# Depthwise convolution taps shared among three engines: GpSimd takes three of sixteen feature tiles

### Which function is being tuned?

```python
def conformer_conv(h, pw1_w, pw1_b, dw_w, dw_b, ln_g, ln_b, pw2_w, pw2_b):
    u = h @ pw1_w + pw1_b
    u = u[..., :CONV_CH] * jax.nn.sigmoid(u[..., CONV_CH:])
    u = lax.conv_general_dilated(u, dw_w[:, None, :], window_strides=(1,),
                                 padding=[(CONV_WIDTH // 2, CONV_WIDTH // 2)],      # CONV_WIDTH = 31
                                 dimension_numbers=('NWC', 'WIO', 'NWC'),
                                 feature_group_count=CONV_CH) + dw_b               # CONV_CH = 2048
    mu = jnp.mean(u, axis=-1, keepdims=True)
    var = jnp.mean(jnp.square(u - mu), axis=-1, keepdims=True)
    un = (u - mu) * lax.rsqrt(var + NORM_EPS) * ln_g + ln_b
    return jax.nn.silu(un) @ pw2_w + pw2_b
```

### Which lines change?

GpSimd computes tiles 3, 4 and 5, one after the other: a multiplication into one of two temporary halves and an addition to `cu` for each tap, and one operation with the bias for tap 0. VectorE has tiles 0 to 2, then 6 and 7, then 8 to 10. TensorE has tiles 11 to 15, and waits for GpSimd before the sums. The buffers for the two tap weight sets that fall away go with them.

```diff
-PE_F = 7
-PE_EARLY = 6
+PE_F = 5
+POOL_F = (3, 4, 5)
+DVE_F = ((0, 1, 2), (6, 7), tuple(range(8, KT - PE_F)))
...
+        POOL_MIX, POOL_CONV = 102, (2 * TAPS - 1) * len(POOL_F)
...
+        def pool_taps(pool, steps):
+
+            G, tmp = nc.gpsimd, sqj.rearrange("p (s t) -> p s t", s=2)
+            assert steps.base + steps.n == POOL_MIX, steps.base + steps.n
+            for i, f in enumerate(POOL_F):
+                pool.wait_ge(glu_ok, f // 4 + 1)
+                for t in range(TAPS):
+                    x, w_col = gpad[:, f, t:t + SEQ], dwc[:, f, t:t + 1]
+                    if t == 0:
+                        steps.inc(G.tensor_scalar(cu[:, f, :], x, w_col, col_of("dwb", f), ALU.mult, ALU.add))
+                    else:
+                        if t >= 3:
+                            pool.wait_ge(pool_s, steps.base + steps.n - 2)
+                        steps.link(G.tensor_scalar(tmp[:, t % 2, :], x, w_col, None, ALU.mult))
+                        steps.inc(G.tensor_tensor(cu[:, f, :], cu[:, f, :], tmp[:, t % 2, :], ALU.add))
+            assert steps.base + steps.n == POOL_MIX + POOL_CONV
...
                 if n == 20:
                     pool.wait_ge(mrow_st, 16 * (ADA_M + ADA_L))
+                    pool_taps(pool, steps)
                     pool.wait_ge(tap_ps, PE_F)
...
-            late_taps = [(f, t) for f in range(PE_EARLY, PE_F) for t in range(TAPS)]
             for f in range(PE_F):
                 tap_quarters(f)
-                for g, t in late_taps[11 * f:11 * f + 11]:
-                    tap_weights(g, [t])
...
-            order = iter([(f, t) for fs in (range(0, 4), range(4, KT - PE_F)) for t in range(TAPS) for f in fs])
+            order = iter([(f, t) for fs in DVE_F for t in range(TAPS) for f in fs])
...
-                    if t == TAPS - 1 and f in (3, KT - PE_F - 1):
+                    if t == TAPS - 1 and f in (DVE_F[0][-1], DVE_F[-1][-1]):
                         convolved()
...
             pe.wait_ge(conv_ok, 1)
+            pe.wait_ge(pool_s, POOL_MIX + POOL_CONV)
             column_sums(MEAN_BANK, channels, 0, True, False)
             quarters_summed(PE_F - 1).then_inc(tap_ps, 1)
             pe.wait_ge(conv_ok, 2)
-            pe.wait_ge(tap_out, 4)
+            pe.wait_ge(tap_out, 12 - (KT - PE_F))
```

More of the change, by code:

```diff
@@ L296, in build_trunk @@
             with ExitStack() as t:
-                wtap_late = sb(t, "wtap_late", [P, 4 * SEQ])
                 quarters = sb(t, "quarters", [P, 2, 4, SEQ])
@@ L312, in build_trunk @@
             taps_in = lambda x, n=TAPS: x[:, 0:n * 32].rearrange("p (t c) -> p t c", c=32)
[L313 to L316, removed]
+            wtap = [taps_in(x) for x in (flat_of(cu[:, KT - 4:KT, :]), gate[:, 0:4 * SEQ], gate[:, 4 * SEQ:8 * SEQ],
+                                         flat_of(line[:, 0:2, :]), flat_of(line[:, 2:4, :]))]
             def tap_weight(f, t):
-                if f == 0:
-                    return wtap_front[:, t, :] if t < FRONT else wtap_back[:, t - FRONT, :]
                 return wtap[f][:, t, :]
@@ L2129, in sync_rest, with pool_rest @@
             sp.wait_ge(out_done, 64)
-        def pool_rest(pool):
+        def pool_taps(pool, steps):
[13 more added lines that the diff above has]
+            assert steps.base + steps.n == POOL_MIX + POOL_CONV
+        def pool_rest(pool, steps):
             stage_end(pool, 3)
@@ L2229, in act_rest @@
                 act_split(act, m + 1, m + 1 + B_OFF, NB,
-                          (lambda c, f=n - 1: tap_weights(f, range(8 * c, min(8 * c + 8, TAPS)))) if 1 <= n <= PE_EARLY else None)
+                          (lambda c, f=n - 1: tap_weights(f, range(8 * c, min(8 * c + 8, TAPS)))) if 1 <= n <= PE_F else None)
                 act.wait_ge(pe_chunk, 4 * m + 4)
@@ L2755, in _ @@
             rwkv_pool(pool, steps, False)
-            pool_rest(pool)
+            pool_rest(pool, steps)
         @block.scalar
```

### What did one profiled run look like?

One profiled execution on the slowest core, in us unless ns is written; L12 is line 12 of the kernel. 1 busy time (PEld: TensorE's weight loads), 2 busy tenths in 40 slices (PEclk: granted clock), 3 DMA queues, 4 the chain that ended last, 5 costly groups with the idle time before them and its releaser, 6 DMA issues.

```text
span 3138.2 us, 53077 instructions
## 1 busy us (share of the span) xinstructions
PE 2977.5 (95%) x22382; PEld 2443.5 (78%) x22382; DVE 2125.2 (68%) x2609; ACT 1281.7 (41%) x1594; POOL 377.4 (12%) x534
## 2 busy tenths in 40 slices
PE   5899999887999998999999999999989999999999
PEld 2588988636778776888887888899757888888887
DVE  3577766567777875578778778669955655555554
ACT  1322221165555553344443444456443433434342
POOL 1000000003453440012222221000000000000000
PEclk9799999999999998999999999999989999999999
DMA  9986887792000033678878888655325655565653
GB/s 326 353 290 225 306 311 264 258 366 87 23 14 14 22 70 137 198 267 295 283 274 300 290 287 294 222 175 186 125 85 176 196 188 188 190 191 190 193 178 131
DMA packets 306028, 640.80 MB, mean 204 GB/s; under 512 B 19036, under 2 KB 23938, under 8 KB 303586
## 3 DMA queue, kind: packets, MB, share of 16 engines
q1 hardware_dynamic: 269280, 529.94, 50.1%
q0 software_dynamic: 28384, 94.76, 9.2%
q10 hardware_dynamic: 8128, 12.72, 1.1%
HBM read 623.81 MB, written 13.40 MB: 203 GB/s over the span
## 4 chain that ended last, share of the span: by engine, by line
PE 74%; DVE 11%; DMA 8%; issue 4%; ACT 2%; ACTq 0%; SPq 0%; DVEq 0%
PE ps L467 40%; PE ps L506 11%; PE ps L508 6%; DMA line<-in_ada_w_dram 3%; DMA raw<-in_ada_w_dram 3%; DVE line L2080 2%; PE ps L486 2%; PE ps L1786 2%; DVE split_lo L444 1%; DMA late<-in_ada_w_dram 1%; PE ps L2605 1%; PE ps L404 1%; PE ps L1947 1%; PE ps L1899 1%; DVE rw_mt L1493 1%
## 5 line engine op out<-in xcount | busy, mean ns | idle before, releaser
L444 DVE TENSOR_TENSOR split_lo<-raw,split_hi 128x2048 fp32r<-128x2048 f32 (+1 forms) x372 | 849.1, 2285 | 465.9 <-ACT split_hi L432 458.4
L432 ACT ACTIVATE split_hi<-raw 128x2048 fp32r<-128x2048 f32 x368 | 700.8, 1911 | 1076.2 <-PE ps L467 750.2
L506 PE MATMUL ps<-xa,split_hi 128*128 128x512 f32 x2048 | 722.4, 398 | 5.1 <-ACT xa L665 4.2
L508 PE MATMUL ps<-xa,split_lo 128*128 128x256 f32 x2048 | 574.2, 280 | 0.0
L506 PEld LDWEIGHTS ps<-xa,split_hi 128*128 128x128 f32 x2048 | 385.7, 188 | 99.5 <-ACT xa L665 4.5
L467 PE MATMUL ps<-split_hi,hT_hi 128*128 128x512 f32 x992 | 387.2, 390 | 0.9 <-DVE split_lo L444 0.9
L508 PEld LDWEIGHTS ps<-xa,split_lo 128*128 128x128 f32 x2048 | 387.6, 189 | 0.2
L467 PE MATMUL ps<-split_hi,hT_lo 128*128 128x512 f32 x992 | 386.0, 389 | 0.0
L467 PE MATMUL ps<-split_lo,hT_hi 128*128 128x512 f32 x992 | 386.0, 389 | 0.0
L467 PEld LDWEIGHTS ps<-split_hi,hT_hi 128*128 128x128 f32 x992 | 186.2, 188 | 41.8 <-issue 3.5
L467 PEld LDWEIGHTS ps<-split_hi,hT_lo 128*128 128x128 f32 x992 | 186.2, 188 | 39.0
(11 more groups left out here) (436 smaller groups left out, 4644.6 us busy)
## 6 DMA issues: line engine op xcount, KB each, us to landing
raw<-in_mlp_w_dram SPq DMA_DIRECT2D x256, 1024.0 KB, 5.4
raw<-in_ada_w_dram SPq DMA_DIRECT2D x64, 1024.0 KB, 9.1
raw<-in_mix_in_w_dram SPq DMA_DIRECT2D x48, 1024.0 KB, 5.8
raw<-in_conv_pw_w_dram SPq DMA_DIRECT2D x48, 1024.0 KB, 5.2
gate<-in_ada_w_dram SPq DMA_DIRECT2D x172, 256.0 KB, 5.0
line<-in_ada_w_dram POOLq DMA_DIRECT2D x171, 256.0 KB, 5.0
late<-in_ada_w_dram POOLq DMA_DIRECT2D x85, 256.0 KB, 5.0
tmpa<-in_ada_w_dram SPq DMA_DIRECT2D x84, 256.0 KB, 4.9
```

The costliest lines, as they stand in the source:

```text
L432: nc.scalar.activation(split_hi[:, c, :, 0:n], raw[:, c, :, 0:n], ACT.Copy).then_inc(hi_done, 1)
L444: nc.vector.tensor_tensor(split_lo[:, c, :, 0:n], raw[:, c, :, 0:n], split_hi[:, c, :, 0:n], ALU.subtract).then_inc(lo_done, 1)
L506: pe.matmul(ps[:, base + j, :], split_hi[:, c, kk, j * P:(j + 1) * P], both, start=(k == 0), stop=False, skip_group_check=True)
L508: mm = pe.matmul(ps[:, base + j, 0:SEQ], split_lo[:, c, kk, j * P:(j + 1) * P], xa_hi[:, k, :], start=False, stop=(k == KT - 1), skip_grou ...
```

### What were the times without the change?

| what | value |
|---|---|
| median of three runs | 3139.61 us (3136.61 to 3150.87) |
| the profiled execution, span | 3138.2 us |
| TensorE busy | 2977.5 us, 95% |
| VectorE busy | 2125.2 us, 68% |
| ScalarE busy | 1281.7 us, 41% |
| GpSimd busy | 377.4 us, 12% |

### What was expected?

TensorE's first product, with VectorE nearly full, then TensorE's own taps were taken as bounds. The 15 us from two tiles were judged lost to GpSimd's length and VectorE's slowing; 20 us more gave 3160 us, range 3130 to 3195.

### What happened to the run time?

New time over old: 1.0114, so slower.

| | before | after |
|---|---|---|
| median, us | 3143.05 (4 runs, 3136.61 to 3150.87) | 3174.74 (4 runs, 3173.88 to 3182.50) |
| ratio after/before, 95% interval | | 1.0114 (1.0091 to 1.0137) |
| span of the profiled execution, us | 3138.2 | 3173.6 |

The kernel became slower by 1.1%, some 32 to 36 us (32 by the medians, 36 by the ratio, 35 by the profiled spans). (One run of the kernel before, made beside the changed one, has joined the three of the table ahead; hence the median of 3143.05.)

The account below looks back on a forecast made before the run.

Parts of the forecast that it names:

- the mean after the taps: After TensorE's five remaining tiles, the mean was to come 5 to 20 us later than before.
- Two TensorE tiles: End of the convolution taps: removing two TensorE tiles takes 15 us off the path, at 7.3 us a tile.
- only 0.30 us to spare in a chunk: Until 2240 us, VectorE splits weights and squeezes eight taps behind each 5.8 us chunk, with 0.30 us left.
- the end of the first product: Convolution module's first product: TensorE would wait 0.8 to 1.4 us in each of 24 chunks, 20 to 34 us.
- the size of VectorE's loss: VectorE's taps and splits beside GpSimd: 0.35 to 0.5 us lost per GpSimd tap, 17 to 24% of VectorE's time.
- the length of GpSimd's work: GpSimd's 93 taps at about 2.0 us: 186 us from the first gated block, ending near 2297, if slowed up to 2320.
- TensorE's end: TensorE's five remaining tiles, delayed by its waits in the first product, would end between 2298 and 2312 us.

### Why the prediction had the direction right and the size too small

The forecast was 3160 us, 20 us more than before, with a range of 3130 to 3195 us. Measured were 3174.74 us: inside the range and on the right side, but the growth was 32 to 36 us, 1.6 to 1.8 times the forecast one. Beside the median of 3143.05 us, with the fourth run of the kernel before, 3160 us was a growth of 17 us only, and the measured one is about twice that. The forecast had the mean after the taps 5 to 20 us later, and its use came 37.0 us later: from the start of the first gating to the first use of the mean (below: the stage) the kernel before took 189.9 us and the changed one 226.9 us. Two steps of the forecast carry this miss: what a GpSimd tap costs VectorE, and how long GpSimd itself works.

**Main cause.** GpSimd's taps slowed VectorE, and VectorE's splits of the weights into high and low parts held GpSimd, while both engines worked on SBUF. Beside GpSimd, VectorE's taps took 0.62 instead of 0.40 us and a weight chunk (a split and eight taps) 7.56 instead of 5.76 us, so its last tap came 220 us after the first gating instead of 175 us, though it had one tile less. With GpSimd's taps left out and all else as changed, the kernel took 3122.77 us, and the last 56 taps of VectorE 22.26 instead of 34.88 us. With the tiles divided as before and GpSimd's work merely added, it took 3176.65 us, as slow as the changed kernel, although GpSimd was done 29 us ahead of VectorE and TensorE's sums waited 7.07 us for VectorE alone. In the changed kernel both slowed engines end within 0.6 us of each other, and TensorE, done with its own taps, stands still for 6.04 us until they do.

The Trainium skill, "GPSIMD Engine Reference", section 1 (Specifications), says that GpSimd's SBUF interfaces are shared with VectorE, with contention for VectorE's instructions in a two-port mode or with two SBUF inputs. The trace agrees: taps and splits read two SBUF tensors each, and both grew, from 0.40 to 0.62 us and from 2.29 to 2.82 us.

**What held.** Two TensorE tiles were forecast to be worth 15 us; with GpSimd's taps left out the stage was 14.4 us shorter than before. VectorE had been said to have only 0.30 us to spare in a chunk, and this idle time was gone after the change.

**What came out by luck: the end of the first product.** Forecast was that TensorE would wait 0.8 to 1.4 us in each of 24 chunks, 20 to 34 us in all, and its product ended 24.3 us later (2264.3 instead of 2240.0 us). But a chunk grew by 1.8 us, not by 0.8 to 1.4 us: 24 of them are 43 us, and the last gating of the convolution's inputs, which VectorE reaches behind these chunks, came 44 us later in the stage (183.4 instead of 139.2 us). TensorE lost less because VectorE splits one block of weights ahead: from 2110 to 2151 us TensorE was still busy 41.00 of 41 us, and the last four of the 24 splits belong to the next product. Two errors cancelled.

**What failed: the size of VectorE's loss.** The prediction put 0.35 to 0.5 us lost on each GpSimd tap, from an operation in the mixer stage that only a GpSimd addition overlapped. The addition was sized well: it costs VectorE 0.47 us, by the runs with two multiplications and with two additions a tap. But the multiplication was counted as free, and it costs 0.21 us. The measured loss is 0.68 us a tap. It is 28% of a chunk (2.10 of 7.56 us, beside the 5.46 us that VectorE was busy in one before) and 36% of VectorE's time in the last stretch (12.6 of 34.88 us), where 17 to 24% had been forecast. Nor did the forecast name an end for VectorE's own taps. Worked out with its own figures (an estimate: the last taps begin 20 to 34 us later, 56 of them at 0.48 to 0.52 us) that end is near 2295 to 2312 us; it came at 2328.9 us, behind TensorE's.

**What failed: the length of GpSimd's work.** Forecast were 186 us from the first gated block, with an end between 2297 and 2320 us. Measured was an end at 2329.5 us. The pace of a tap was even better than the 2.0 us assumed (1.89 us). (The 186 us lead from 2109.5 to 2295.5 us, not to the 2297 us written; that slip is small beside the miss.) Missing was a wait: a GpSimd operation that comes while a split runs is held until the split is over, 2.96 instead of 1.09 us. In the changed kernel 24 splits fall into GpSimd's time: 24 times some 1.87 us are 45 us, and 90 times 1.89 us are 170 us, together 215 of the 219 us from its first operation to its last. The forecast said that GpSimd may be slowed itself, but gave that no cause and no size, and its 2320 us were 9 us too few.

**What failed, at no cost: TensorE's end.** Its tiles were forecast to end between 2298 and 2312 us and ended at 2323.0 us. Not seen was that after the change four of its five tiles need the last gating, which slipped by 44 us in the stage with VectorE, so that TensorE stood still for 23 us. With VectorE's 32 taps behind its last four splits moved after the last gating, so that this gating came 20 us earlier in the stage, TensorE's taps ended 18 us earlier and the time did not fall (3180.99 us; the stage 227.1 us against 226.9 us): the two slowed engines ended later than TensorE in any case.

**What stays open.** In the changed kernel VectorE and GpSimd end 0.6 us apart, and which of the two would be last under a slightly different division was not tried; nor was a division in which GpSimd has fewer tiles. That the two engines meet at SBUF, and not at something else they share, is not shown by a run of its own: in none of the kernels tried was either of them moved off it. The prices of a single multiplication and a single addition rest on one run each.

### What carries over to other kernels?

An idle GpSimd is no free engine for elementwise work beside a VectorE that is nearly full: each GpSimd operation of 256 columns took time from VectorE here, 0.21 us with one SBUF input and 0.47 us with two, and long VectorE operations held GpSimd in turn. Price such a move by VectorE's loss times the number of GpSimd operations, and set it against what is handed over: 93 taps on GpSimd cost VectorE about 93 times 0.68 = 63 us, and the one tile that VectorE gave away was worth 31 times 0.40 = 12 us. VectorE's busy time says the same: it grew by 50 us although 12 us of work had left it. And a long new wait in the trace is not shown to be the cause until its removal moves the end.

### What did the runs show of the hardware?

- In most meetings of a split and a GpSimd operation, the one that came first kept its pace. In the changed kernel a split of 2048 columns that started 0.06 us behind a GpSimd addition took 2.82 us instead of 2.29 us; the multiplication that came 0.66 us into that split was held to its end, 2.96 instead of 1.09 us. With the tiles divided as before and GpSimd's work added, a split that was under way 0.34 us before the addition kept its 2.28 us, and the addition took 2.54 instead of 0.74 us. The order of the recorded starts does not settle it at close range: with two multiplications a tap, a multiplication that started 0.17 us ahead of the split (2137.15 against 2137.32) was the one held, 3.16 us, and the split kept its 2.28 us. Between VectorE's short taps GpSimd gets in within 0.14 us (1.09 us against 0.95 us, the fastest multiplication of that line).
- GpSimd's multiplication by a column, with one SBUF input, slows VectorE too: eight taps 4.06 instead of 3.25 us. The Trainium skill, "Advanced Engine Details and Errata", section VectorE Performance Modes, notes that the second SBUF port is shared and that GpSimd's instructions and VectorE's two-port ones block each other. The traces agree that the two engines slow each other, and show it here for VectorE's taps with two SBUF inputs; a GpSimd operation cost them 0.21 us with one input and 0.47 us with two.
- VectorE's first operation of a tile (tap 0, which reads one SBUF tensor, a column of weights and a column of biases) grew as well: three of them took 1.85 us in the changed kernel (the first line below) and 1.05 us with GpSimd's taps left out (the second).

```profile
2260.09 1.85 DVE L2434 TENSOR_SCALAR cu<-gpad,dwc,pcol 128x256 f32<-128x256 f32 x3
```

```profile
2229.41 1.05 DVE L2434 TENSOR_SCALAR cu<-gpad,dwc,pcol 128x256 f32<-128x256 f32 x3
```
